# Four seven-product steps instead of three in each feed-forward turn of a hybrid decoder block

**Profile.** How to read it: one execution, slowest core, us unless ns; L and a number is a source line. 1 busy time by engine, 2 the same in 40 slices (tenths; PEclk the granted TensorE clock), 3 DMA queues, 4 the chain that set the end, 5 groups by cost and what they waited for, 6 DMA issues and landing times.

```text
span 1696.8 us, 19785 instructions
## 1 busy us (share of the span) xinstructions
PE 1684.7 (99%) x7575; PEld 1394.2 (82%) x7575; DVE 1354.4 (80%) x1174; ACT 891.9 (53%) x772; POOL 71.1 (4%) x66
## 2 busy tenths in 40 slices
PE   9999999999999999999999999999999999999997
PEld 7888888888888888888888888888888888888886
DVE  5988556566589988888986498888888888898987
ACT  6655443444445555555544465555555555655554
POOL 1000110100020000000000010000000000230000
PEclk9999999999999999999999999999999999999999
DMA  9455565756665555555556556555555555566653
GB/s 374 155 218 199 174 215 181 219 187 198 195 218 213 208 199 199 198 199 194 193 184 223 183 189 211 198 198 198 197 197 198 198 197 197 190 199 222 219 191 111
DMA packets 130624, 340.88 MB, mean 201 GB/s; under 512 B 7420, under 2 KB 7548, under 8 KB 129912
## 3 DMA queue, kind: packets, MB, share of 16 engines
q1 hardware_dynamic: 128720, 334.68, 57.6%
q10 hardware_dynamic: 1832, 5.22, 1.0%
HBM read 333.60 MB, written 2.10 MB: 198 GB/s over the span
## 4 chain that ended last, share of the span: by engine, by line
PE 96%; DVE 2%; issue 1%; ACT 0%; DMA 0%; SPq 0%; DVEq 0%; POOLq 0%; POOL 0%; ACTq 0%
PE ps L1844 10%; PE ps L1843 10%; PE ps L1850 10%; PE ps L2103 9%; PE ps L2105 9%; PE ps L2109 9%; PE ps L1771 7%; PE ps L1772 7%; PE ps L1780 7%; PE ps L2184 4%; PE ps L2185 4%; PE ps L2189 4%; PE ps L1873 1%; PE ps L1868 1%; PE ps L1869 1%
## 5 line engine op out<-in xcount | busy, mean ns | idle before, releaser
L1073 DVE TENSOR_TENSOR w_lo<-w_raw,w_hi 128x2048 fp32r<-128x2048 f32 x308 | 708.6, 2304 | 92.3 <-ACT w_hi L629 90.5
L629 ACT ACTIVATE w_hi<-w_raw 128x2048 fp32r<-128x2048 f32 (+1 forms) x310 | 588.9, 1902 | 313.0 <-issue 140.3
L1843 PE MATMUL ps<-w_hi,xT_hi 128*128 128x512 f32 x420 | 163.4, 389 | 0.0
L1844 PE MATMUL ps<-w_hi,xT_lo 128*128 128x512 f32 x420 | 163.4, 389 | 0.0
L2103 PE MATMUL ps<-w_hi,fT_hi 128*128 128x512 f32 x396 | 156.3, 395 | 0.0
L2105 PE MATMUL ps<-w_hi,fT_lo 128*128 128x512 f32 x396 | 154.3, 390 | 0.0
L1771 PE MATMUL ps<-w_hi,xT_hi 128*128 128x512 f32 x384 | 153.8, 401 | 0.0
L1772 PE MATMUL ps<-w_hi,xT_lo 128*128 128x512 f32 x384 | 149.6, 389 | 0.0
L629 ACT ACTIVATE t_hi<-t_raw 128x1536 fp32r<-128x1536 f32 x45 | 66.8, 1485 | 110.4 <-PE ps L2109 87.8
L2109 PE MATMUL ps<-w_lo,fT_hi 128*128 128x512 f32 x396 | 120.1, 389 | 0.0
L1850 PE MATMUL ps<-w_lo,xT_hi 128*128 128x512 f32 x420 | 111.4, 390 | 0.2 <-DVE w_lo L1073 0.2
(11 more groups left out here) (406 smaller groups left out, 2969.9 us busy)
## 6 DMA issues: line engine op xcount, KB each, us to landing
w_raw<-in_w_in SPq DMA_DIRECT2D x127, 1024.0 KB, 5.0
w_raw<-in_w_gate SPq DMA_DIRECT2D x88, 512.0 KB, 3.6
w_raw<-in_w_up SPq DMA_DIRECT2D x88, 512.0 KB, 4.4
w_raw<-in_w_down SPq DMA_DIRECT2D x44, 1024.0 KB, 5.1
w_raw<-in_w_branch_b SPq DMA_DIRECT2D x16, 1024.0 KB, 5.0
w_raw<-in_w_branch_a SPq DMA_DIRECT2D x16, 1024.0 KB, 5.1
w_raw<-in_w_out SPq DMA_DIRECT2D x16, 1024.0 KB, 5.7
late<-nat ACTq DMA_DIRECT2D x8, 448.0 KB
```

The costliest lines, as they stand in the source:

```text
L629: copy = lambda o, i, **kw: nc.scalar.activation(o, i, ACT.Copy, **kw)
L1073: V.tensor_tensor(w_lo[:, chunk.split, :], w_raw[:, chunk.raw, :], w_hi[:, chunk.split, :].bitcast(F32), ALU.subtract).then_inc(lo_split, 1)
L1843: T.matmul(ps[:, banks[name], :], tile(0, t), moving(0, u), start=begins, stop=False)
L1844: last = T.matmul(ps[:, banks[name], :], tile(1, t), moving(0, u), start=False, stop=False)
```

**Starting point.**

| what | us |
|---|---|
| median of 3 runs (1698.36 to 1698.61) | 1698.43 |
| the profiled execution, its own time | 1698.6 |
| span from its first to its last instruction | 1696.8 |
| TensorE busy | 1684.7 (99%) |
| VectorE busy | 1354.4 (80%) |
| ScalarE busy | 891.9 (53%) |

**Computes.**

```python
hf = rmsnorm(x, norm_ffn[l])
act = jax.nn.silu(jnp.einsum('bsd,df->bsf', hf, w_gate[l])) * jnp.einsum('bsd,df->bsf', hf, w_up[l])
x = x + jnp.einsum('bsf,fd->bsd', act, w_down[l])
```

**Modification.** Every turn has "S" at steps 0, 2, 4 and 6. Both groups now have two plain k, so the first group's forms number 12 instead of 10; two of the 24 lie at the end of `actT`'s place, since `form_hi` and `form_lo` keep 22 places. In step 0 TensorE takes the four products of the main banks first (high parts, then low parts), waits for the fourth add of the turn before (in the first turn for the last block of x1), and then takes P1, P6 and P7. VectorE makes the sums of the next turn's step 0 at stage 6, and those of steps 2, 4 and 6 at stages 0, 2 and 4; the sums no longer stand at the turn's end, ahead of the adds. In the output projection the sums for the first step 0 stand behind the forms' low parts, one stage earlier than those for step 2 stood. The gating product moves from stage 0 to stage 3, the transposes behind steps 4 and 5, their copies to stages 5 and 6. `mT_lo_end` moves by 1024 bytes per partition.

```diff
-STEPS = "ssSsSsSs"
-PAIR_OF = (0, 2, 3, 1, 4, 6, 5, 7)
+STEPS = "SsSsSsSs"
+PAIR_OF = (0, 2, 1, 3, 4, 6, 5, 7)
-PLAIN_OF = (3, 2)
+PLAIN_OF = (2, 2)
...
-        form_raw0 = at("form_raw0", [P, 10, P], F32, LATE)
+        form_raw0 = at("form_raw0", [P, 12, P], F32, LATE)
+        more_hi, more_lo = (at(n, [P, MORE_FORMS, P], F32R, LATE + (FC - 2 + k) * SEQ * 4)
+                            for k, n in enumerate(["more_hi", "more_lo"]))
...
-        mT_lo_end = at("mT_lo_end", [P, KB, SEQ], F32R, R1 + AT)
+        mT_lo_end = at("mT_lo_end", [P, KB, SEQ], F32R, R1 + 34 * P * 4)
...
-        FORM_AT = (0, 10, 22)
+        FORM_AT = (0, 12, 24)
...
 def forms_high(g, raw, at_form, count):
     act.wait_ge(form_step, FORM_STEPS[g + 1])
-    copy(form_hi[:, at_form:at_form + count, :], raw[:]).then_inc(form_hi_done, 1)
+    own = min(count, FORMS - at_form)
+    if own < count:
+        copy(more_hi[:], raw[:, own:, :])
+    copy(form_hi[:, at_form:at_form + own, :], raw[:, 0:own, :]).then_inc(form_hi_done, 1)
...
-                    if not first and j in (3, 4):
-                        act_taken(i - 1, j - 3, banks["FREE"])
+                    if not first and j in (5, 6):
+                        act_taken(i - 1, j - 5, banks["FREE"])
...
 def forms_low(g, raw, at_form, count):
     dve.wait_ge(form_hi_done, g + 1)
...
+    if own < count:
+        V.tensor_tensor(more_lo[:], raw[:, own:, :], more_hi[:].bitcast(F32), ALU.subtract)
...
                     if n == NB - 1 and q == 2:
                         forms_low(0, form_raw0, FORM_AT[0], FORM_AT[1])
-                    if n == NB - 1 and q == BC - 1:
                         weight_sums(FIRST_S, 0)
...
-                    if j in (FIRST_S, FIRST_S + 2):
+                    if j in (0, 2, 4):
                         weight_sums(j + 2, i)
-                    if first and j == FIRST_S:
+                    if first and j == 2:
                         f_low(NB - 1, NB, 2, 1)
                         forms(1, form_raw1, PLAIN_OF[1])
-                    if first and j == FIRST_S + 1:
+                    if first and j == 3:
                         forms_low(1, form_raw1, FORM_AT[1], FORM_AT[2] - FORM_AT[1])
...
                         pair_split(0, i + 1)
+                    if j == LAST_S and not last:
                         weight_sums(FIRST_S, i + 1)
...
-                    if not first and j == 0:
+                    if not first and j == 3:
                         swiglu(i - 1)
...
+                if j == FIRST_S:
+                    main = [part for part in parts if part[0] not in extra]
+                    for part in main:
+                        high(part)
+                    pe.wait_ge(lo_split, c.count(1))
+                    for part in main:
+                        low(part)
+                    if starts(i):
+                        pe.wait_ge(dve_out, V_FFN)
+                    else:
+                        pe.wait_ge(c_step, i * 5 - 1)
+                    parts = [part for part in parts if part[0] in extra]
                 for part in parts:
                     last = high(part)
                 last.then_inc(hi_used, 1)
...
-                    if first and j == FIRST_S:
-                        pe.wait_ge(dve_out, V_FFN)
...
-                    if not first and j == FIRST_S:
-                        pe.wait_ge(c_step, i * 5 - 1)
...
-                    if not first and j in (2, 3):
-                        turn_act(i - 1, j - 2, free)
+                    if not first and j in (4, 5):
+                        turn_act(i - 1, j - 4, free)
```

**Forecast.** TensorE, busy 99% of the span, was taken to bound the kernel. Turn 0's 4.0 us, 1.4 for turns 1 to 10 (0.14 each, saving included) and 0.5 once add 5.9 to 1698.43: 1704.3 us, range 1699.8 to 1709.0.

**Outcome.** Run time stayed within half a per cent, up by 0.37%.

The changed kernel takes **1704.8 us** (median of 6 runs, 1704.47 to 1705.33), the kernel before in the same session 1698.46 us (6 runs): a ratio of 1.0037, interval 1.0027 to 1.0047. The forecast was 1704.3, slower. The profiled execution has 1704.47 us at a span of 1702.7, 0.3 under its median.

What follows compares the result with a forecast made beforehand.

Steps and rivals of the forecast that it cites:

- The saving: TensorE in each of 11 turns: three matmuls fewer at 0.227 us each, 0.68 us a turn, 7.5 us in all.
- The wait at step 0: Start of each steady turn: TensorE waits for VectorE's fourth add, losing 0.82 us, bounds 0.6 and 1.0.
- The moved parts: Rest of each turn, including the moved gating product and transposes: cost nothing, bounds 0 and 0.4 us a turn.
- The first turn: Turn 0: uncovered sums of step 0 make step 1 start 3.4 us late; the turn ends 4.0 us late.
- The wait at step 4: Turn 0: w_lo of step 3 and step 4's split come late; 0.6 us of wait, bounds 0 and 1.2.
- the extra wait of turn 1: Start of turn 1: t_hi comes some 0.5 us later than in a steady turn, paid once.
- all covered: Rival: every turn's waits are covered and only TensorE's work counts; 1690.9 us, faster; chance 6%.
- only the first turn pays: Rival: later turns' adds are covered, the first step 0's sums are not; 1695.6 us, within 0.2%; chance 7%.
- VectorE falls behind for good: Rival: w_lo of step 1 is 0.5 us late each turn; 1709.3 us; chance 8%.
- The clock falls: Rival: after each of ten waits a step of 24 matmuls runs at 1.2 GHz; 54 us more, 1759; chance 1%.

Runs made afterwards that it cites:

- fifth_early: The changed kernel with both fifth_later's order of the adds and early_sums' earlier first sums; 1695.38 us, ratio 0.9985.
- adds_first: The changed kernel with VectorE's first four adds ahead of w_lo and t_lo, and step 0's high-weight matmuls before its low ones; 1701.45 us, ratio 1.0020.
- wlo0_twice: The changed kernel with w_lo of step 0 made twice in turns 1 to 10; 1734.39 us, ratio 1.0212.
- gating_back: The changed kernel with the gating product, its transposes and their copies put back to their earlier stages; 1704.85 us, ratio 1.0039.
- early_sums: The changed kernel with the first sums of turn 0 made one stage earlier; 1703.14 us, ratio 1.0030.
- first_turn: fifth_early with, in turn 0, w_lo ahead of t_lo in step 0, only P7 waiting for x1, step 1's split before the squares; 1694.56 us, ratio 0.9978.
- fifth_later: adds_first with the fifth add behind w_lo of step 1 and the silu that needs it one stage later; 1696.95 us, ratio 0.9993.
- idle_placed: The kernel before, in turns 1 to 10 with step 5's w_lo made twice and a value-neutral maximum behind step 7's w_lo; 1698.05 us, ratio 1.0000.
- idle_filled: The kernel before the change with w_lo of steps 5 and 7 made twice in every turn; 1706.22 us, ratio 1.0048.

**Why the prediction was right.**

- **The saving** of 0.227 us a matmul held: fifth_early's turn, without a wait, is 41.87 us long, 0.57 under the 42.44 before, where 0.68 was forecast; about 0.1 us a turn is left at w_lo of step 1.
- **The wait at step 0**: forecast 0.82 us, measured 0.86; the fourth add was put at 8.82 behind the start of step 7 and ended at 8.86. The turn was to last 42.58 and lasts 42.65 to 42.70, the bounds being 42.36 and 42.76. adds_first and wlo0_twice show that this chain is the cause: the wait disappears when the adds are ahead of it, and takes on the whole of a doubled w_lo. The turn is 0.03 to 0.08 longer than 42.44 - 0.68 + 0.86 = 42.62; where that lies stays open.
- **The moved parts** at nothing: shown by gating_back, for the gating product, its transposes and its copies.
- **The first turn**: step 1 was to be 3.4 us late and is 3.6; turn 0 was to end 4.0 late, and ends 4.1. The sums were to end at 987.6; they end at 986.94, which with the shift of 0.73 is 987.67. The wait at step 4 was put at 0.6, and 0.33 of idle were found; this, and the 0.2 us at step 1, are the lower clock, which the sum left out: in wlo0_twice, at full clock, step 1 is 3.4 late and the idle at step 4 is 0.59. The term for the extra wait of turn 1 was too large (1.32 with the steady part; 1.05 + 0.11 found). That late sums are the cause is shown for the 1.6 us that early_sums gives back; for the rest of the 4.1 it is read from the rows, with first_turn's 0.8 us as support.
- **Sum**: 5.9 us forecast, 6.3 between the medians. The 5.9 between the two profiled executions agrees by luck: turn 0 has 4.1 for 4.0 and the ten other turns 2.5 for 1.9, 6.6 in all, and the front part, which nobody forecast, happened to be 0.7 shorter.

Of the rivals, *all covered* (1690.9) and *only the first turn pays* (1695.6) needed the fourth add by 8.17; it came at 8.86. The second of them is nearly what fifth_later does once the order is changed (1696.95, with the 0.1 us a turn that is left). *VectorE falls behind for good* was wrong for this kernel: no wait at w_lo of step 1. But its place was real, and adds_first met it as soon as the first wait was gone, which I failed to see when I wrote that run's expectation. *The clock falls* happened at one place, in turn 0, and the prediction counted no cost for it there; it made step 1 0.27 us late, which the wait at step 4 took up. That it cost nothing is luck. In all ten turns with the wait at step 0 the clock stayed at 1.00, as forecast.

The Trainium skill (TensorE: Matmul & The Clock Gate, "Wait — 56ns, not 53.3ns?") puts warm matmuls of 512 columns 215.7 ns apart and cold ones 426.7; here they stand 227 apart at the full clock, and at the lower level 0.43 us as the page has it.

**What to carry to other kernels.**

What an instruction added to an engine costs was set, in turns 1 to 10, by its place in that engine's queue and not by the engine's busy share: 3.9 us a turn on VectorE cost nothing in one place (idle_placed), and 2.2 us at another cost all of their length (wlo0_twice). This holds while the engine has pauses left; in turn 0 VectorE has almost none from step 1 on, and added work cost 2.9 us there (idle_filled). When a wait is taken away, look at once for the next thinnest margin, counted from the new and earlier time; a margin that stands behind a wait is borrowed from it. Price matmuls by the distance of their starts, waits by the distance too, and add the slower start after a wait (0.11 us here).

**What the hardware showed that was not expected.**

- The granted clock went to its lower level after a single idle stretch of 2.44 us (turn 0 of the changed kernel), and stayed there for about 3 us of dense matmuls. But in wlo0_twice the same idle stretch in the same turn left it at 1.00, so the length of the idle alone does not decide. With the same work behind a wait of 1.1 us (early_sums) it stayed at 1.00.
- In wlo0_twice, waits of 1.44 and 1.18 us that lie 2.4 us apart (1175.37 to 1177.77) came in every turn from 1 to 10 (the first was 1.77 us in turn 1 and 1.27 in turn 10), but the clock fell in four of them only, every third turn: 1, 4, 7 and 10, at a price of 1.6 us where it can be read. What decides between the turns was not settled. The Trainium skill (TensorE: Matmul & The Clock Gate, "A second HAM failure mode: psum-queue depth-cycling") describes a clock that goes up and down with TensorE's short idles between groups of matmuls; these four turns agree with that, while the changed kernel's ten turns, each with one idle of 0.4 to 0.9 us and a clock of 1.00, show that such idles can also leave it alone.
- The profiled execution of the changed kernel ran its unchanged front part 0.73 us faster than the kernel before. The runs here show that such a difference is ordinary: the last fT_lo of 1024 columns on VectorE, at the end of the front part, starts at 974.44 in the changed kernel and at 975.18, 974.82 and 975.59 in the kernel before, idle_placed and idle_filled, which share that part. Why it varies is open.
